# Eight weight panels as three products of rounded parts instead of f32 products, in a decoder step on eight cores

### What does this kernel compute?

```python
def _project_in(x, w_in, b_f, w_a2, b_a):
    ...
    qa, ka, va, fa, qb, kb, vb, rb, alr, ga, gb = jnp.split(x @ w_in, idx, axis=-1)
    ...

def _merge(x, o_a, o_b, rb, ga, gb, gla_norm_g, w_pa, w_pb, w_o, g, b):
    ...
    ob = (ob.reshape(*lead, GLA_V) * jax.nn.silu(rb.astype(jnp.float32))).astype(x.dtype)
    y_a = o_a.reshape(*lead, FOX_W).astype(x.dtype) @ w_pa
    y_b = ob @ w_pb
    mixed = jax.nn.sigmoid(ga) * y_a + jax.nn.sigmoid(gb) * y_b
    return _layer_norm(ALPHA * x + mixed @ w_o, g, b)

def _ffn(x, w_gate, w_up, w_down, g, b):
    hdn = jax.nn.silu(x @ w_gate) * (x @ w_up)
    return _layer_norm(ALPHA * x + hdn @ w_down, g, b)
```

### What does the change do?

The four panels of q and the four of rb (panels 2 to 9) go from 8 f32 matmuls to 24 float32r matmuls: for each of the 8 blocks of 128 rows, high weights x high rows, high weights x low rows, low weights x high rows. The rows are split once, into `xo`, with a zero column to make 130. The weights are split panel by panel, with a copy on ScalarE (`make_high`) and a subtraction on VectorE that overwrites the f32 panel (`make_low`). The high parts of panels 4 to 9 take the last three far slots, so the loads of the units that belong there wait until panel 9 is done. Two more raw buffers take loads of the past's weights earlier. In the tail, the first half of the third last down product is put ahead of the wait for the sampled row's sum, the one-column sums go in twos instead of ones, and the first half of the last product is put ahead of the sampled row's next sum. Several semaphores are merged.

```diff
@@ -99,7 +99,7 @@
-RAW_OF = [0, 1] * 6 + [2, 3, 0, 1, 2, 0, 1, 0, 1, 0]
+RAW_OF = [0, 1] * 6 + [2, 3, 4, 5, 0, 1, 4, 5, 0, 1]
@@ -187,6 +187,10 @@
 LG_ROWS = LG_AGAIN + RANK + 1
+
+OWN_SPLIT = range(2, 10)
+OWN_SPARE = 3
+
@@ -334,6 +340,8 @@
         qT, qbT, silr = put("qT", [P, PAIRS, N]), put("qbT", [P, 2, N]), put("silr", [P, GH, N])
+        xo = nc.alloc_sbuf_tensor_at("xo", [P, KT, 2, N + 1], F32R,
+                                     offset=WH0 + size([P, PAIRS, N]) + size([P, 2, N]) + size([P, GH, N]))
         sg = put("sg", [P, KT, 2, N])
@@ -376,6 +384,10 @@
+        near_low = nc.alloc_sbuf_tensor_at("near_low", [P, NEAR * SLOT], F32R, offset=WH1)
+        far_low = nc.alloc_sbuf_tensor_at("far_low", [P, FAR * SLOT], F32R, offset=XPARTS)
+        early_high = nc.alloc_sbuf_tensor_at("early_high", [P, 2, SLOT], F32R, offset=PROBS)
+
         mm, tr = nc.tensor.matmul, nc.tensor.transpose
@@ -387,6 +399,20 @@
             return ring[:, at * SLOT:at * SLOT + words]
+
+        def slots_low(u):
+
+            at, words = PLACES[u][0], UNITS[u][2]
+            ring, at = (near_low, at) if at < NEAR else (far_low, at - NEAR)
+            return ring[:, at * SLOT:at * SLOT + words]
+
+        def own_high(n):
+
+            n -= OWN_SPLIT[0]
+            if n < 2:
+                return early_high[:, n, :]
+            at = FAR - OWN_SPARE + (n - 2) % OWN_SPARE
+            return far_low[:, at * SLOT:at * SLOT + SLOT]
@@ -427,6 +453,8 @@
                     sp.wait_ge(sem("w_low"), used[-1] + 1)
+                elif raw_of(i) >= 4:
+                    sp.wait_ge(sem("nb_ready"), 1)
                 elif raw_of(i) >= 2:
@@ -470,6 +498,8 @@
                     sp.wait_ge(*unit_done(U_V1))
+                if u == SLOTS - OWN_SPARE:
+                    sp.wait_ge(sem("turn_full"), TURN_OF[PANELS[OWN_SPLIT[-1]]] + 1)
                 if before is not None:
@@ -798,7 +828,21 @@
+            def own_split(kind, i):
+                n = PANELS.index((kind, i))
+                out = turn((kind, i))[:, 0:N + 1]
+                pe.wait_ge(sem("own_low"), max(3, n - OWN_SPLIT[0] + 2))
+                high, low = own_high(n), slots_low(n)
+                for k in range(KT):
+                    block = slice(P * k, P * k + P)
+                    for part in range(2):
+                        mm(out, high[:, block], xo[:, k, part, :], start=(k == 0 and part == 0), stop=False)
+                    last = mm(out, low[:, block], xo[:, k, 0, :], start=False, stop=(k == KT - 1))
+                turn_done(last)
+
             def own(kind, i):
+                if PANELS.index((kind, i)) in OWN_SPLIT:
+                    return own_split(kind, i)
                 turn_done(panel("own", PANELS.index((kind, i)), xown, turn((kind, i))[:, 0:N]))
@@ -1107,21 +1151,22 @@
-                for k in itertools.islice(sums, 1):
+                for k in itertools.islice(sums, 2):
                     ins = mm(sample_out[:, k:k + 1], acc[:, P * k:P * k + P], ones[:, 0:1], start=True, stop=True)
...
                         full(ins)
+            down(b, (0,))
             pe.wait_ge(sem("summed"), UT)
-            down(b, (0, 1), sample_sum)
+            down(b, (1,), sample_sum)
             down(c, (0,), sample_sum)
+            down(d, (0,))
             out = out_bank()
...
             full(mm(out[:, 0:KT], ones, zs[:, :], start=True, stop=True))
-            down(d, (0,))
+            down(c, (1,))
             out = out_bank()
...
             full(mm(out[:, 0:KT], ones, zs2[:, :], start=True, stop=True))
-            down(c, (1,))
             down(d, (1,))
@@ -1322,14 +1367,28 @@
                         act.wait_ge(sem("kd_ready"), 5)
-                        act.wait_ge(sem("w_low"), 2 * U_VB0 + 1)
+                        act.wait_ge(sem("w_low"), 2 * U_X0 + 6)
                     else:
...
                 read((f"vb{i}", MINE), vbs[:, 0, 2 * P * i:2 * P * i + 2 * P], ACT.Copy, width=2 * P)
-            values(1, TOKENS)
+
+            def make_high(n):
+                slot, _, use = PLACES[n]
+                act.wait_ge(slot_loaded[slot], 16 * use)
+                if n - 2 - OWN_SPARE >= OWN_SPLIT[0]:
+                    act.wait_ge(sem("turn_full"), TURN_OF[PANELS[n - OWN_SPARE]] + 1)
+                do(own_high(n)[:, :], slots(n), ACT.Copy).then_inc(sem("own_high"), 1)
+            act.wait_ge(sem("state_full"), 2)
+            values(1, TOKENS[:3])
+            make_high(2)
+            values(1, TOKENS[3:6])
+            make_high(3)
+            values(1, TOKENS[6:])
+            act.wait_ge(sem("xown_set"), 16)
+            do(xo[:, :, 0, 0:N], xown[:, :, :], ACT.Copy).then_inc(sem("own_high"), 1)
@@ -1339,8 +1398,10 @@
                 read(("qb", i), qbT[:, i, :], ACT.Copy, scale=GDK ** -0.5)
+                make_high(4 + i)
             for i in range(4):
                 read(("q", i), qT[:, i, :], ACT.Copy, scale=DH ** -0.5)
+                make_high(6 + i)
                 if i == 0:
@@ -1695,19 +1756,29 @@
             dve.wait_ge(sem("state_full"), 2)
-            step(ve.memset(pt[:, LAST, :], 0.0))
...
                 rows = slice(GDK * (h % 2), GDK * (h % 2) + GDK)
-                ve.tensor_copy(st[rows, h // 2, :], psum[rows, 1, P * h:P * h + P]).then_inc(sem("st_ready"), 1)
+                ve.tensor_copy(st[rows, h // 2, :], psum[rows, 1, P * h:P * h + P]).then_inc(sem("fin_ready"), 1)
             dve.wait_ge(sem("state_full"), 3)
-            dve.wait_ge(sem("st_ready"), 4)
+            dve.wait_ge(sem("fin_ready"), 4)
             for h in range(GH):
...
                                         op0=ALU.mult, op1=ALU.add).then_inc(sem("fin_ready"), 1)
+
+            def make_low(n):
+                m = n - OWN_SPLIT[0]
+                dve.wait_ge(sem("own_high"), m + (1 if m < 2 else 2))
+                ve.tensor_tensor(slots_low(n), slots(n), f(own_high(n)), ALU.subtract).then_inc(sem("own_low"), 1)
+            make_low(2)
+            make_low(3)
+            dve.wait_ge(sem("own_high"), 3)
+            step(ve.memset(f(xo[:, :, :, N:N + 1]), 0.0))
+            ve.tensor_tensor(xo[:, :, 1, 0:N], xown[:, :, :], f(xo[:, :, 0, 0:N]), ALU.subtract)\
+                .then_inc(sem("own_low"), 1)
@@ -1723,6 +1794,7 @@
                 step(ve.tensor_copy(qblk[rows, :, e:e + 1], qbT[rows, :, P:P + 1]))
+            make_low(4)
@@ -1731,16 +1803,21 @@
                                         op1=ALU.add).then_inc(sem("sst_ready"), 1)
+            make_low(5)
             for e in range(2):
...
                     .then_inc(sem("gsc_ready"), 1)
+            make_low(6)
+            make_low(7)
+            dve.wait_ge(sem("turn_full"), TURN_OF["q", 1] + 1)
+            step(ve.memset(pt[:, LAST, :], 0.0))
...
             dve.wait_ge(sem("late_added"), 3)
-            ve.tensor_copy(qrep[:, :, :], qT[:, :, P:P + 1].to_broadcast([P, PAIRS, P])).then_inc(sem("qrep_ready"), 1)
+            ve.tensor_copy(qrep[:, :, :], qT[:, :, P:P + 1].to_broadcast([P, PAIRS, P])).then_inc(sem("newp_ready"), 1)
             ve.tensor_tensor(newp[:, :].rearrange("p (j c) -> p j c", c=1), qT[:, :, P:P + 1], kT[:, :, SMP:SMP + 1],
@@ -1807,7 +1884,9 @@
                     ve.reciprocal(sg[:, g, :, :], sg[:, g, :, :]).then_inc(sem("sg_ready"), 1)
+            make_low(8)
             largest(0)
+            make_low(9)
             scaled(0)
@@ -2038,10 +2117,10 @@
             step(ve.tensor_tensor(gs[:, :], zs[:, :], lnp[:, 2, :], ALU.mult))
+            dve.wait_ge(sem("y_full"), 1)
+            step(ve.bn_stats(stats[:, 0, :], psum[:, Y_BANKS[0], :]))
             out = out_bank()
             ve.tensor_reduce(ssum[:, 1:2], out[:, 0:KT], AX.X, ALU.add).then_inc(sem("var_ready"), 1)
-            dve.wait_ge(sem("y_full"), 1)
-            step(ve.bn_stats(stats[:, 0, :], psum[:, Y_BANKS[0], :]))
             dve.wait_ge(sem("rstd_ready"), 2)
...
                                     op1=ALU.add).then_inc(sem("y_ready"), 1)

```

More of the change, by code:

```diff
@@ L322, in build @@
                 for i in range(2)]
+        raw += [nc.alloc_sbuf_tensor_at(f"raw{4 + i}", [P, SLOT], F32,
+                                        offset=VT + size([P, TILES, 2 * P]) + size([P, SLOT]) * i) for i in range(2)]
         put = over(RAW, top[0] - RAW)
@@ L540, in _ @@
                 gather(vc[:, p, :], IN["cache_v"], p, "vc_loaded")
-            pool.wait_ge(sem("fin_ready"), 4)
+            pool.wait_ge(sem("fin_ready"), 8)
             pool.dma_start(OUT["gla"], fin[:, :, :]).then_inc(sem("stored"), 16)
@@ L733, in past_there @@
                 if PAST[n] == LAST:
-                    pe.wait_ge(sem("kd_again"), 1)
+                    pe.wait_ge(sem("kd_high"), 6)
             def past(n, k):
@@ L840, in _ @@
             pe.wait_ge(sem("k_read"), 3)
-            pe.wait_ge(sem("fin_ready"), 4)
+            pe.wait_ge(sem("fin_ready"), 8)
             pe.wait_ge(sem("cleared"), Q_FIRST_CLEARED)
@@ L850, in _ @@
```

(26 more changed lines are left out.)

### Where does the old version spend its time?

The page is one execution under the profiler, slowest core; times in us unless marked ns, Lnnn a source line. Parts: engine busy times, 40 slices in busy tenths (PEclk is TensorE's granted clock), DMA queues, the critical chain, the costliest instruction groups (busy, mean ns, idle before and its releaser), DMA issues.

```text
span 424.2 us, 7972 instructions; the slowest of 8 cores (420.7 to 424.2 us)
## 1 busy us (share of the span) xinstructions
PE 411.4 (97%) x3239; PEld 389.0 (92%) x3239; DVE 237.8 (56%) x375; ACT 172.7 (41%) x337; POOL 68.0 (16%) x75
## 2 busy tenths in 40 slices
PE   7799999999999999999999999999999999999993
PEld 3799999999899999999999986999999999999982
DVE  3664101884626570033679998763788556665555
ACT  3553216481523531117654768310564233322340
POOL 0001320016101103342840462000000000000000
PEclk9699999999999999999999999999999999999998
DMA  7794300033326846299999643359929999999501
GB/s 172 254 283 129 100 3 2 4 99 99 132 75 219 248 133 217 77 296 307 331 326 341 222 144 100 101 150 316 347 82 290 323 338 342 336 315 330 206 0 51
DMA packets 25670, 83.15 MB, mean 196 GB/s; under 512 B 4008, under 2 KB 5697, under 8 KB 25506
## 3 DMA queue, kind: packets, MB, share of 16 engines
q1 hardware_dynamic: 23122, 75.45, 55.4%
q0 software_dynamic: 2512, 7.20, 5.5%
HBM read 81.23 MB, written 1.40 MB: 195 GB/s over the span
## 4 chain that ended last, share of the span: by engine, by line
PE 95%; DMA 2%; DVE 1%; issue 1%; SPq 0%; ACT 0%; DVEq 0%
PE psum L798 33%; PE psum L631 11%; PE psum L654 6%; PE psum L656 6%; PE psum L655 6%; PE psum L1081 2%; PE psum L1085 2%; PE psum L1083 2%; PE psum L884 2%; PE psum L832 2%; DMA xs<-xT 2%; PE psum L875 2%; PE psum L1001 2%; PE psum L1006 2%; PE psum L749 2%; PE psum L750 2%
## 5 line engine op out<-in xcount | busy, mean ns | idle before, releaser
L654 PE MATMUL psum<-wh,xh 128*128 128x256 f32 (+1 forms) x208 | 59.4, 286 | 0.0
L655 PE MATMUL psum<-wl,xh 128*128 128x256 f32 (+1 forms) x208 | 59.0, 284 | 0.0
L656 PE MATMUL psum<-wh,xl 128*128 128x256 f32 (+1 forms) x208 | 59.0, 284 | 0.0
L798 PEld LDWEIGHTS psum<-x,far 128*128 128x128 f32 x464 | 53.1, 191 | 0.5
L798 PE MATMUL psum<-x,far 128*128 128x129 f32 x464 | 53.4, 274 | 0.0
L654 PEld LDWEIGHTS psum<-wh,xh 128*128 128x128 f32 x208 | 39.2, 188 | 0.1
L655 PEld LDWEIGHTS psum<-wl,xh 128*128 128x128 f32 x208 | 39.2, 188 | 0.0
L656 PEld LDWEIGHTS psum<-wh,xl 128*128 128x128 f32 x208 | 39.2, 189 | 0.0
L1548 DVE TENSOR_TENSOR wl<-raw,wh 128x1024 fp32r<-128x1024 f32 (+1 forms) x20 | 24.3, 1231 | 24.7 <-ACT wh L1145 24.6
L798 PE MATMUL psum<-xown,far 128*128 128x129 f32 x288 | 35.1, 276 | 0.0
L798 PEld LDWEIGHTS psum<-xown,far 128*128 128x128 f32 x288 | 33.3, 191 | 0.5 <-ACT rden L1160 0.2
(11 more groups left out here) (382 smaller groups left out, 890.2 us busy)
## 6 DMA issues: line engine op xcount, KB each, us to landing
far<-w_ffn SPq DMA_DIRECT2D x33, 512.0 KB, 15.2
raw<-w_all SPq DMA_DIRECT2D x19, 512.0 KB, 4.4
far<-w_own SPq DMA_DIRECT2D x18, 512.0 KB, 19.4
far<-w_down SPq DMA_DIRECT2D x17, 512.0 KB, 12.7
near<-w_ffn SPq DMA_DIRECT2D x11, 512.0 KB, 13.2
near<-w_own SPq DMA_DIRECT2D x8, 512.0 KB, 17.1
xs<-xT SPq DMA_DIRECT2D x7, 522.0 KB, 6.2
far<-w_merge SPq DMA_DIRECT2D x6, 512.0 KB, 9.8
```

Source lines behind the costliest of these rows:

```text
L654: mm(out, xh[:, k, cols_of(t)], high[:, k, :], start=(k == 0), stop=False)
L655: mm(out, xh[:, k, cols_of(t)], low[:, k, :], start=False, stop=False)
L656: last = mm(out, xl[:, k, cols_of(t)], high[:, k, :], start=False, stop=(k == KT - 1))
L798: ins = mm(out, w[:, k, :], x[:, k, :], start=(k == 0), stop=(k == w.shape[1] - 1))
```

### How long did it take before?

| | before |
|---|---|
| time, median of 3 runs | 425.61 us (424.68 to 425.94) |
| the profiled execution's own time | 425.98 us |
| its span, slowest core | 424.2 us (the cores: 420.7 to 424.2) |
| TensorE matmuls busy | 411.4 us, 97% |
| TensorE weight loads busy | 389.0 us, 92% |
| VectorE busy | 237.8 us, 56% |
| ScalarE busy | 172.7 us, 41% |
| GpSimd busy | 68.0 us, 16% |
| TensorE's share of the chain that ended last | 95% |

### What did the forecast say?

TensorE was taken to bound the kernel where the change acts, on the chain of waits for 95% of the span. 425.6 + 7.3 (products) + 0.7 (waits) - 0.8 (tail) = 432.8 us, range 428.8 to 436.5 us.

### Did it help?

Slower: a run takes 1.7% more time than it did.

The changed kernel takes 432.64 us (median of 5 runs) against 425.42 us for the kernel before beside it: a ratio of 1.0172, 95% interval 1.0140 to 1.0204. The spans of the eight cores went from 420.7 to 424.2 us to 426.5 to 430.4 us. Two of the five runs of the changed kernel, at 448.16 and 449.34 us, had a lower granted clock (0.93) on two cores of one die and are left out of the ratio.

The account below looks back on a forecast made before the run.

Parts of the forecast that it names:

- The main step: In the eight split panels, float32r weight loads keep starts about 0.113 us apart: 2.71 us a panel, 7.3 us more for eight.
- The strongest way to the other side: Split panels: loads hidden or not repeated, products about 0.06 us, eight panels save 2.8 us, kernel 422.5 us; faster: chance 0.14.
- The waits: At the first split panel and around the first probabilities, 0.7 us of waits were allowed.
- the raw buffers give nothing: In the stretch of the past's weight loads, two more buffers gain nothing, as TensorE hardly waits there.
- The tail: At the kernel's end, the 0.69 us wait for the sampled row's sum and part of 0.20 us go: 0.8 us back.

### Why was the prediction right in its total, and where its steps missed?

The prediction was 432.8 us, from 7.3 us more in the products, 0.7 us of waits and 0.8 us back in the tail; 432.64 us was measured against 425.42 us.

**The main step, that the weight load sets the cost of a product, was right, and it is the cause of the measured slowdown.** Eight panels went from 16 f32 records to 24 float32r matmuls, and both follow one another every 0.112 us, so a panel went from 1.80 to 2.70 us and eight of them cost 7.2 us more. The prediction had 2.71 us. The runs show it from five sides. With 66 instead of 130 moving columns the matmuls kept 0.113 us; with 64 instead of 128 weight columns they fell to 0.062 us. With a fourth product, on weights just used, the panel stage (from the end of the past's values to the product behind the last rb panel) grew to 38.6 us from the 31.4 us that it took without it and without the waits below, the price of 64 more loads. With two products joined into one of 260 columns, 390 columns passed in 0.23 instead of 0.335 us. With the panels put back to f32 and the rest of the change kept, the kernel took 423.84 us and the panel stage its old 24.3 us.

The Trainium skill, "TensorE: Matmul & The Clock Gate", section "LDWEIGHTS (loading the stationary operand)", gives a load as its columns divided by 1.2, in ns, whatever the rows: 107 ns for 128 columns. The traces agree nearly: 0.112 us from start to start. Its section "Weight-path perf modes — Fast Weight Load (FWL) and DoubleRow" has the quick load only for types other than fp32. In the trace before a load of 128 float32r columns took 188 ns and one of bf16 98 ns, so float32r was loaded about as slowly as f32 (191 ns).

**The strongest way to the other side** was that the loads are hidden, or not repeated for the same weights, and a product costs its columns, 0.06 us. Its price for the columns is right, as the 0.062 us with 64 weight columns show. But neither condition holds: the products stay 0.112 us apart, also where one uses the weights of the one before. Its sum was off as well: 425.6 - 2.8 - 0.8 makes 422.0 us, not 422.5 us.

**The waits were sized nearly right, but half of their place was wrong.** 0.7 us was allowed for the first split panel and for the first probabilities. At the first split panel TensorE did not wait; on one core of eight the stage lost 0.3 us at the second. The waits were 0.59 and 0.34 us before the third and fourth rb panel, because ScalarE's copy of the last split panel stood ahead of the first probabilities and so ahead of the read of the first rb panel. With that copy alone put behind the read, the panel stage went from 32.5 to 31.4 us.

**That the raw buffers give nothing was wrong by a little.** The stage of the past's values went from a median of 57.8 us, with cores up to 58.7 us, to 57.5 us, and it is 57.5 us in every run that had the two more buffers. No run had the buffers alone, so that they did it is argued and not shown.

**The tail was mis-sized.** 0.8 us was to come back, from the wait of 0.69 us for the sampled row's sum and part of one of 0.20 us. The first went, the second stayed. TensorE did come to its last product 1.0 us sooner after the merge began, but the way from there to the end grew from 6.6 to 7.1 us, and about 0.5 us is left. The step that failed is that only TensorE's waits were counted. The sampled row's second sum has less of TensorE's work behind it, and VectorE does the first half's statistics before it finishes that sum; so VectorE's last statistics, which had started 0.44 us after the start of TensorE's last product, start 0.83 us after it.

**About 1 us in the start was in no term.** With the panels put back to f32 and the rest of the change kept, the kernel was 1.8 us below the kernel before, and only 0.7 us of it lies in the values, the tail and the end. The rest lies before the first matmul on the late tokens, where the two kernels' traces have medians of 57.0 and 58.05 us (55.3 to 60.5 us over the cores of the kernel before and the changed one). The cause is open.

The waits and the tail missed by 0.3 us upward, the buffers by 0.3 us downward, and the start by about 1 us downward. That the total is within 0.2 us of the measured time is partly luck; the term of 7.2 us is not.

### What carries over to other kernels?

Count weight loads before columns: where few columns move for each 128 weight columns, three float32r products cost 24 loads where f32 costs 16, and the smaller number of columns is worth nothing. Float32r parts pay where the moving side is wide enough to cover the load. Rows of the trace after show it with 348 moving columns, six float32r matmuls of the past's keys and three f32 matmuls (six records) of the first scores:

```profile
25.42 1.11 PE L661 MATMUL psum<-xh,wh 128*128 128x348 f32 x6
26.37 1.13 PE L661 MATMUL psum<-xh,wl 128*128 128x348 f32 x6
...
193.73 1.97 PE L876 MATMUL psum<-kT,q_first 128*128 128x348 f32 x6
195.54 0.61 PE L878 MATMUL psum<-nb,selb 128*128 128x348 bf16 x3
```

A float32r product takes (26.37 - 25.42) / 6 = 0.16 us, three take 0.48 us, and one f32 matmul takes (195.54 - 193.73) / 3 = 0.60 us. With 129 or 130 columns it is 0.34 us against 0.22 us. Two parts that share one load as one matmul of 260 columns did not beat f32 here either: 1.84 us a panel against 1.80 us, with the addition of the two halves left out.

Before shortening TensorE's work behind engines that just keep up, look at all that they do in that stretch. With two products a panel took 1.8 us, while the splitting took ScalarE 1.1 us and VectorE 1.2 us one after the other and ScalarE's first two reads of the rb panels lay 3.1 us apart, with other work between them; the gain turned into waits, and the granted clock fell to half. No run had the two products together with ScalarE's last copy put behind its first read of an rb panel, so how much of the waits came from that copy is open.

### What did the runs show of the hardware that was not expected?

TensorE's clock can fall without its queue running empty. In the run with 66 moving columns a q panel still had a matmul every 0.112 us, with no wait inside and the busy time at 100%, and yet the granted clock went from 1.00 to 0.50 (2.4 to 1.2 GHz) at about 193 us on the slowest core, and on seven of the eight cores in all. The first scores took 3.83 instead of 1.97 us for it. With 130 columns at the same spacing it stayed at 1.00 on all eight cores.

It also fell after waits. With two of the three products TensorE had less to do, waited 1.8 to 2.4 us for ScalarE in each core's rb panels, and the clock stood at half for 7 to 14 us. So the kernel with a third less work in its split panels took 435.73 us and the one with all of it 432.64 us. The changed kernel's own waits in the rb panels, 0.59 and 0.34 us, left the clock at 1.00.
